# Four weight sums per seven-product unit, computed on GpSimd instead of VectorE

### What does this kernel compute?

```python
g = jax.nn.sigmoid(gate_pre + P['b_gate'][l]).reshape(B, N, N_BRANCH, D_MODEL)   # gate_pre: columns of h @ w_in
...
h2 = rmsnorm(x, P['g_pre_ffn'][l]) * (1 + scale2) + shift2
ff = (jax.nn.silu(h2 @ P['w_ffn_gate'][l]) * (h2 @ P['w_ffn_up'][l])) @ P['w_ffn_down'][l]
```

### What does the change do?

For all units from the third of each stretch on (10 of the gates, 18 of the feed-forward part), the four sums move from VectorE's list to GpSimd's. GpSimd starts those of unit `w + 1` at step `("wu", w, 0)`, after both halves of that unit's weights have landed and after all seven low parts of unit `w` are written; each of its operations that reads an earlier result waits for it through the same semaphore `fs_done` as before. The sums of the first two units of each stretch stay on VectorE.

```diff
+            def wide_sums(w):
+
+                pool.wait_ge(fraw_in[w % 2], 32 * (w // 2 + 1))
+                pool.wait_ge(flo_done, 7 * w)
+                a11, a12, a21, a22 = [quarter(w, j) for j in range(4)]
+                s1, s2, s4 = [ssum[:, j, :] for j in range(3)]
+                nc.gpsimd.tensor_tensor(s1, a21, a22, ALU.add).then_inc(fs_done, 1)
+                pool.wait_ge(fs_done, 4 * w + 1)
+                nc.gpsimd.tensor_tensor(s2, s1, a11, ALU.subtract).then_inc(fs_done, 1)
+                pool.wait_ge(fs_done, 4 * w + 2)
+                nc.gpsimd.tensor_tensor(s4, a12, s2, ALU.subtract).then_inc(fs_done, 1)
+                nc.gpsimd.tensor_tensor(a21, a11, a21, ALU.subtract).then_inc(fs_done, 1)
...
+                elif step[0] == "wu" and step[2] == 0:
+                    w = step[1]
+                    if w != first_wide(w) and w + 1 < (NG if w < NG else WT):
+                        wide_sums(w + 1)
...
                 if q == 0:
                     operand_lo(w, 6)
-                    if more and w:
-                        weight_sums(w + 1)
...
                     operand_lo(w, 6)
-                    if more and w > NG:
-                        weight_sums(w + 1)
```

### What does the profiler show before the change?

One profiled execution on the slowest core, in us unless ns is written; L12 is line 12 of the kernel. 1 busy time (PEld: TensorE's weight loads), 2 busy tenths in 40 slices (PEclk: granted clock), 3 DMA queues, 4 the chain that ended last, 5 costly groups with the idle time before them and its releaser, 6 DMA issues.

```text
span 1116.2 us, 18505 instructions
## 1 busy us (share of the span) xinstructions
PE 1095.2 (98%) x7088; PEld 1029.1 (92%) x7088; DVE 812.2 (73%) x1446; ACT 530.6 (48%) x1004; POOL 89.8 (8%) x149
## 2 busy tenths in 40 slices
PE   6999999999999999999999999999999999999997
PEld 4799998789999999999999988999999999988886
DVE  5748987869878788886778647999987777633434
ACT  5534453535444336655653248555555555433431
POOL 2052322000000021010000012000000000000002
PEclk9999999999999999999999999999999999999999
DMA  9675662453721203444266345134322332424112
GB/s 367 236 238 162 187 191 75 135 168 99 68 62 40 69 27 100 159 143 152 77 208 218 99 151 170 59 131 145 120 77 77 119 108 77 132 70 175 57 38 95
DMA packets 42918, 141.78 MB, mean 127 GB/s; under 512 B 9392, under 2 KB 10960, under 8 KB 41168
## 3 DMA queue, kind: packets, MB, share of 16 engines
q1 hardware_dynamic: 38752, 131.64, 37.0%
q0 software_dynamic: 4080, 8.97, 2.5%
HBM read 127.93 MB, written 12.60 MB: 126 GB/s over the span
## 4 chain that ended last, share of the span: by engine, by line
PE 67%; DVE 0%; ACT 0%; issue 0%; POOLq 0%; POOL 0%; ACTq 0%
PE ps L2414 22%; PE ps L2415 22%; PE ps L2416 22%; PE ps L2800 0%; PE ps L2773 0%; PE ps L2606 0%; PE ps L2604 0%; ACT h L1674 0%; DVE bo_lo L1790 0%; DVE x L2393 0%; ACT bo_hi L1322 0%; DVE h_lo L2384 0%; ACT yb_junk L1344 0%; DVE x L2397 0%; ACT tmp_sb L1618 0%
## 5 line engine op out<-in xcount | busy, mean ns | idle before, releaser
L2416 PE MATMUL ps<-h_hi,w_lo 128*128 128x320 f32 x880 | 271.9, 309 | 0.0
L2415 PE MATMUL ps<-h_lo,w_hi 128*128 128x320 f32 x688 | 212.6, 309 | 0.0
L2414 PE MATMUL ps<-h_hi,w_hi 128*128 128x320 f32 x624 | 195.5, 313 | 0.1
L2416 PEld LDWEIGHTS ps<-h_hi,w_lo 128*128 128x128 f32 x880 | 165.2, 188 | 0.0
L2414 PE MATMUL ps<-w_hi,h_hi 128*128 128x512 f32 x418 | 164.8, 394 | 0.0
L2416 PE MATMUL ps<-w_hi,h_lo 128*128 128x512 f32 x418 | 162.8, 390 | 0.0
L2415 PE MATMUL ps<-w_lo,h_hi 128*128 128x512 f32 x418 | 162.8, 389 | 0.0
L2415 PEld LDWEIGHTS ps<-h_lo,w_hi 128*128 128x128 f32 x688 | 129.2, 188 | 0.1
L1699 DVE TENSOR_TENSOR w_lo<-raw,w_hi 128x1024 fp32r<-128x1024 f32 x85 | 102.6, 1221 | 32.3 <-ACT w_hi L1239 31.3
L1239 ACT ACTIVATE w_hi<-raw 128x1024 fp32r<-128x1024 f32 x85 | 88.3, 1054 | 69.3 <-PE ps L2416 62.9
L2414 PE MATMUL ps<-h_hi,w_lo 128*128 128x320 f32 x384 | 119.1, 310 | 0.0
(11 more groups left out here) (314 smaller groups left out, 2126.4 us busy)
## 6 DMA issues: line engine op xcount, KB each, us to landing
raw<-in_w_blocks SPq DMA_DIRECT2D x182, 512.0 KB, 3.9
ada<-in_w_first SPq DMA_DIRECT2D x8, 1024.0 KB, 20.0
gdram<-stage SPq DMA_DIRECT2D x8, 640.0 KB, 6.9
gt<-gdram SPq DMA_DIRECT2D x8, 640.0 KB, 4.8
xline<-x SPq DMA_DIRECT2D x5, 512.0 KB, 5.1
x<-xline SPq DMA_DIRECT2D x5, 512.0 KB, 7.7
xt<-in_x_sample SPq DMA_DIRECT2D x4, 512.0 KB, 5.7
condr<-in_cond_rows POOLq DMA_DIRECT2D x2, 1024.0 KB, 7.9
```

Source lines behind the costliest of these rows:

```text
L2414: nc.tensor.matmul(dst, wh, xh, start=first, stop=False, skip_group_check=resumed)
L2415: nc.tensor.matmul(dst, wh, xl, start=False, stop=False, skip_group_check=resumed)
L2416: return nc.tensor.matmul(dst, wl, xh, start=False, stop=last, skip_group_check=resumed)
```

### How long did it take before?

| what | value |
| --- | --- |
| time, median of 3 runs | 1117.72 us (1117.64 to 1118.89) |
| span of the profiled execution | 1116.2 us |
| PE busy | 1095.2 us (98%) |
| VectorE (DVE) busy | 812.2 us (73%) |
| ScalarE (ACT) busy | 530.6 us (48%) |
| GpSimd (POOL) busy | 89.8 us (8%) |
| chain that ended last: PE, lines 2414 to 2416 | 22% of the span each |
| granted TensorE clock, all 40 slices | 9 tenths or more |

### What did the forecast say?

The prediction took TensorE to bound both stretches, so the 77 us taken off VectorE would gain nothing and GpSimd's sums would fit. The terms summed to zero, giving 1118.2 us, with a range of 1117.0 to 1130.0 us.

### Did it help?

The kernel now needs 1.3% more time.

The changed kernel took 1132.55 us (median of 4 runs, 1131.91 to 1133.18), the kernel before on the same chip 1117.68 us (1117.45 to 1118.89): a ratio of 1.0127, 95% interval 1.0115 to 1.0140. It is slower by 1.3%.

What follows compares the result with a forecast made beforehand.

Steps and rivals of the forecast that it cites:

- TensorE bounds both stretches, and VectorE's freed time buys nothing: Gate and feed-forward stretches: TensorE busy in all 90 and 130 us; 77 us taken off VectorE gains nothing by itself.
- A sum takes 1.5 us on GpSimd, or 2.1 us with one VectorE operation waited for: Moved sums in 28 units: 1.5 us each, 6 us a unit; 1.5 + 0.6 us each with a VectorE wait.
- The fourth sum may come 10.4 us into the unit, and ScalarE's spare time takes that in: Each unit: four held-up sums take 8.4 us, the fourth comes at 10.4; ScalarE wants it at about 9, but has slack.
- The sum is zero: Both stretches: moving four sums a unit from VectorE to GpSimd changes the kernel's time by nothing.
- four holds of 1.2 us: VectorE, second stage: holds by GpSimd would need 4.8 us a unit, against about 1.2 us idle plus 2.8 freed.
- The way to slower: Eight units with extra multiply-and-sum: held-off VectorE runs each some 1 us past TensorE, giving 1126 us; slower by over 0.2%: 0.35.

### Why was the prediction wrong?

The prediction was 1118.2 us, near no change, with a range up to 1130.0 us. The kernel before took 1117.68 us and the changed one 1132.55 us, 1.3% slower.

**The main cause.** While GpSimd runs a sum, which reads SBUF, VectorE's operations with both inputs in SBUF wait for it, and a low part of 0.69 us takes up to 1.83 us. In the 14 units in which VectorE has norm steps or multiply-and-sum operations besides, its list then reaches the sums of banks late, ScalarE waits for those (4.01 us in one gate unit), takes its next snapshot late, and TensorE stops for up to 1.0 us. What shows it: with the same four GpSimd operations run on planes that no engine waits for, and the sums of those 28 units made by nobody, the kernel was as slow, at a ratio of 1.0127 (1.0106 to 1.0147) to the kernel before, where the change itself has 1.0127. With memsets in place of the sums, which hold VectorE off nowhere, and signals whose fourth comes 6.5 us after GpSimd's start, the ratio was 0.9999 (0.9989 to 1.0009). With GpSimd used only in the 14 units without that extra work it was 1.0000 (0.9991 to 1.0010).

**TensorE bounds both stretches, and VectorE's freed time buys nothing.** Right. With the sums of those 28 units left out altogether, on both engines, VectorE's busy time in 90 us of the gate stage fell from 76.77 to 62.41 us, TensorE started 621 matmuls in both, and the ratio was 0.9995 (0.9985 to 1.0004).

**A sum takes 1.5 us on GpSimd, or 2.1 us with one VectorE operation waited for.** Near: 112 sums took 179.1 us, 1.60 us each. The part that was waiting is smaller than the 0.6 us reckoned: in one gate unit the sum that started beside no earlier VectorE operation took 1.29 us, and the three that started with 0.47 to 0.59 us of one still to run took 1.62 to 1.72 us.

**The fourth sum may come 10.4 us into the unit, and ScalarE's spare time takes that in.** In its own terms the slack was set too wide, though it isn't what cost the time. With memsets in place of the sums, which leave VectorE alone, a fourth signal 6.5 us after GpSimd's start cost nothing (0.9999, 0.9989 to 1.0009), and one 7.6 us after it already cost 0.42% (1.0028 to 1.0056). From the fourth signal ScalarE still has three high parts and three other operations to do before the low part that starts the next sums; in the second of these runs signal to next start took 4.95 us (805.59 to 810.54), and 7.6 + 4.95 is 12.6 us, more than TensorE's unit of 12.3.

**"The sum is zero."** This is the step that failed: the prediction put the cost of the two engines' holding each other up at nothing in its likeliest case. It had the hold in its rows (an operation of 0.94 us where 0.69 is usual), reckoned with four holds of 1.2 us, 4.8 us a unit, against 1.2 us of idle time and 2.8 us freed, which is 0.8 us short, and gave no reason why that would cost nothing. The trace has 4.0 us of holds in a gate unit with a norm step, for 2.66 us given back, and 7.9 us in two feed-forward units with the multiply-and-sum, for 5.3 us. So the freed time is more than used up by the holds, 1.07 to 1.14 us each where an operation of 128x512 meets most of a sum, against some 0.66 us that a sum had cost VectorE. As time, the term was 0, and between the two profiles the change costs 13.8 us.

**The way to slower.** The mechanism was named: VectorE held off in the eight units with the multiply-and-sum, about 1 us each, 1126 us. Those eight units lost 8.5 us (the lag behind the kernel before was 6.9 us at the stretch's last sums on VectorE, 727.1 for 720.25 us, and 15.4 us at the last sums of all, 953.05 for 937.70 us), as was said. What it left out is the gate stretch, where the six units with norm steps lost another 5.5 us (6.9 less the 1.4 that the profile had ahead of both stretches). There VectorE was busy 76.8 of 90 us on average, which looks like room; but in one of these units before, its 1.4 us of idle time were two waits for ScalarE at the end of the unit, and such a wait can't be moved to where the holds are. In the changed kernel such a unit took 14.40 us for 12.82 us, with 1.6 us of idle time on VectorE still in it.

**What wasn't separated.** No run put a price on a single hold by its size (half as many elements on GpSimd, say), and none took away the norm steps or the multiply-and-sum alone: that it is their length which leaves no room is argued from the timelines and from the run that kept GpSimd out of those units.

### What carries over to other kernels?

Before work is moved to GpSimd from a VectorE that has idle time, ask first whether the freed time is on the path; here leaving the sums out altogether gave a ratio of 0.9995, with 1 inside its interval (0.9985 to 1.0004). Then look at what VectorE will run beside it: a GpSimd operation of 128x512 with inputs in SBUF cost VectorE up to 1.1 us when it met one with both inputs in SBUF, more than the 0.69 us that the same work took on VectorE. Read the room unit by unit, in the units with the most work, and count only idle time that stands where the delay will fall.

### What did the runs show of the hardware?

The delay depends on what both operations read. VectorE's sums of a PSUM bank with an SBUF plane stayed at 0.48 us beside a GpSimd sum, and VectorE's two-SBUF-input operations stayed at 0.69 to 0.70 us beside GpSimd's memsets, which ran for 7.6 us of each unit; beside GpSimd's sums they went to 1.8 us. The Trainium skill, "SBUF — State Buffer", section "Who interferes with whom", states that a VectorE instruction with two SBUF inputs contends with a GpSimd instruction that reads SBUF, not with one that only writes it; both sets of rows agree. The same page of the Trainium skill, section "Summary: rules for kernel authors", says that the second to issue is blocked until the first is done. The trace agrees: the low part at 476.68 us began 0.01 us after the sum at 476.67 us (1.29 us long) and lost 1.14 us.

How long a hold is follows from where the GpSimd operation ends. In that gate unit the four sums end at 477.96, 479.66, 481.37 and 483.05 us, and the four VectorE operations of 128x512 that began beside them end at 478.51, 480.21, 481.92 and 483.61 us, each 0.55 or 0.56 us later, whether they began 0.01 or 0.79 us after the sum. In the feed-forward units a multiply-and-sum of 128x1024 that began beside a sum ended 1.08 us after it, and an operation of 128x320 0.35 us after it. Undisturbed these take 1.22 and 0.49 us, and the low part 0.69, so in all three a held operation ends its own length less 0.14 us after the sum does, and one that begins as the sum does loses the most.

In the run with the same GpSimd operations on planes that no engine waits for, TensorE once stopped for 2.00 us, and from 0.8 us after it had started again a dozen matmuls followed each other at 0.27 us in place of 0.15: the granted clock was 0.66 from 790 to 795 us, a part of that stretch at the 1.2 GHz level. No stop in the changed kernel was longer than 1.0 us, and its granted clock in the two stages was 1.00.

I had not expected that VectorE would lose so regularly. In the gate unit each of the four sums hit one VectorE operation, and none of the sums was stretched beyond 1.72 us; in the feed-forward units with the multiply-and-sum, sums took up to 2.28 us.
